# Splitting the first input projection into two contraction halves and re-placing the early weight loads

### Which function is being tuned?

```python
mod = (jax.nn.silu(cond) @ lp['w_mod'] + lp['b_mod'])[:, None, :]
sh1, sc1, g1, sh2, sc2, g2 = jnp.split(mod, 6, axis=-1)
u = h * (1.0 + sc1) + sh1
m, k, v, s_final = mixing_sublayer(u, lp, rope, ctx_k, ctx_v, s0)
...
proj = u @ lp['w_in']
```

### Which lines change?

The loads come in the order tile 0, tile 1, first input matrix, tile 2, tile 3, second input matrix, fifth tile. The first three tiles go to the EXTRA slots. The tiles' columns are reordered so that tiles 0 and 1 give the shift and scale of chunks 0 to 3, tiles 2 and 3 those of chunks 4 to 7. The first input matrix is loaded in two halves of the contraction, the second one behind tile 3. TensorE multiplies chunks 0 to 3 of the first piece between the tiles and chunks 4 to 7 after them, into the same banks. The transposes of the input are split in the same way, and ScalarE takes token tile 0, VectorE token tile 1, and both share tile 2. Of the dummy products three are left.

```diff
-MOD_COLS = (0, 1, 2, 3, 4, 5, 10, 11, 6, 7, 8, 9)
+MOD_COLS = (0, 2, 1, 3, 4, 5, 10, 11, 6, 7, 8, 9)
...
+FIRST_MODS = 2
+FIRST_IN_EXTRA = (0, 1, 3)
+USED_LATE = {("in", 0, 0): 2.5, ("w2", 0, 12): 1.5, ("in", 1, 0): 1.5,
...
-ORDER = [("mod", 0, i) for i in range(MOD_FIRST)]
+ORDER = [("mod", 0, i) for i in range(FIRST_MODS)] + [("in", 0, 0)] + [("mod", 0, i) for i in range(FIRST_MODS, MOD_FIRST)]
...
+    if _l == 0:
+        _at = ORDER.index(("in", 0, 1))
+        ORDER[_at - 1:_at + 1] = ORDER[_at], ORDER[_at - 1]
...
+        if n in FIRST_IN_EXTRA:
+            slot = RING + FIRST_IN_EXTRA.index(n)
...
+                    if (kind, l, i) == ("in", 0, 0):
+                        sp.wait_ge(cst_in, 16)
+                        sp.dma_start(dst[:, 0:k], src[:, 0:k]).then_inc(cst_in, 16)
+                        rest_of_first.append((dst[:, k:2 * k], src[:, k:2 * k], landed))
+                        return
...
+                    if (kind, l, i) == ("mod", 0, MOD_FIRST - 1):
+                        dst, src, landed = rest_of_first[0]
+                        sp.dma_start(dst, src).then_inc(landed, 16)
...
-                    for i in range(MOD_FIRST):
-                        keep_running(bank[0], (0, 0, 8, 5)[i])
-                        mod_rows(0, i, bank[0])
-                        mod_turn(0, i, 0, bank[1])
+                    for i in range(FIRST_MODS):
+                        mod_rows(0, i, bank[6])
+                        mod_turn(0, i)
+                        if i == 0:
+                            pe.wait_ge(x_in_s, 16 * NT)
+                            for t in range(NT):
+                                turn_x(0, t)
+                    keep_running(bank[6][:, DEC:], 3)
...
-                    pe.wait_ge(modt_cp, MOD_FIRST)
-                    keep_running(bank[0], 4)
-                    w = weights(0)
-                    for t in range(NT):
-                        first_piece(t, range(3))
+                    pe.wait_ge(cst_in, 32)
...
+                    pe.wait_ge(ua_up, 1)
+                    first_half(0, range(3))
+                    pe.wait_ge(ud_up, 1)
+                    first_half(1, (0,))
+                    mod_rows(0, 2, bank[6])
+                    pe.wait_ge(ud_up, 2)
                     for t in range(NT):
+                        turn_x(1, t)
+                    mod_turn(0, 2)
+                    first_half(1, (1, 2))
+                    mod_rows(0, 3, bank[6])
+                    first_half(2, (0,))
+                    mod_turn(0, 3)
+                    first_half(2, (1, 2))
+                    weights(0)
+                    for t in range(NT):
+                        second_half(t)
```

More of the change, by code:

```diff
@@ L59 @@
 IN_MODS_LATER = (0, 2, 3, 2, 0, 1)
-MOD_COLS = (0, 1, 2, 3, 4, 5, 10, 11, 6, 7, 8, 9)
+MOD_COLS = (0, 2, 1, 3, 4, 5, 10, 11, 6, 7, 8, 9)
 MOD_IN_FRONT = (12, 11)
 IN_DONE = (3, 18, 25, 32, 35, 41)
-USED_LATE = {("w2", 0, 12): 1.5, ("in", 1, 0): 1.5,
+FIRST_MODS = 2
+FIRST_IN_EXTRA = (0, 1, 3)
+USED_LATE = {("in", 0, 0): 2.5, ("w2", 0, 12): 1.5, ("in", 1, 0): 1.5,
              ("in", 0, 1): 1.5, ("in", 0, 2): 3.5, ("in", 0, 3): 1.5,
@@ L85 @@
     for _i in range(len(IN_COLS)):
-        ORDER += [("in", _l, _i)] if _l == 0 or _i >= EARLY_IN else []
+        ORDER += [("in", _l, _i)] if _i >= EARLY_IN else []
         ORDER += [("mod", _l, MOD_FIRST + i) for i in range(sum(_mods[:_i]), sum(_mods[:_i + 1]))
                   if _l == 0 or i >= TAIL_MODS]
+    if _l == 0:
+        _at = ORDER.index(("in", 0, 1))
+        ORDER[_at - 1:_at + 1] = ORDER[_at], ORDER[_at - 1]
     ORDER += [("mod", _l + 1, i) for i in range(MOD_FIRST)] if _l + 1 < DEPTH else []
@@ L103, in place_items @@
     for n, (kind, _, _) in enumerate(ORDER):
-        if kind in ("mod", "in", "out"):
+        if n in FIRST_IN_EXTRA:
+            slot = RING + FIRST_IN_EXTRA.index(n)
+        elif kind in ("mod", "in", "out"):
             slot, turn = min(range(RING), key=lambda i: last[i] + USED_LATE.get(ORDER[last[i]], 0) if last[i] >= 0 else i - RING), 0
@@ L128, in item_dmas @@
     kind, _, i = item
-    return 4 if kind == "out" else 7 if kind == "in" and i == 2 else 1 if kind == "over2" else 2
+    return 4 if kind == "out" else 7 if kind == "in" and i == 2 else 1 if kind == "over2" or item == ("in", 0, 0) else 2
 def landed_value(n):
@@ L483, in u_values @@
         def u_values(k, t):
-            by_dve = t + 1 if k == 0 else NT + k - 1 + (1 if t == NT - 1 else 0)
-            return NT * k + t + 1, by_dve
+            if k == 0:
+                return ((3, 2), (3, 3), (4, 4))[t]
+            return NT * k + t + 2, NT + k + (1 if t == NT - 1 else 0)
         def u_ready(eng, k, t):
@@ L697, in expert @@
                 return a[name][l, bass.ds(e, 1)].rearrange("o r n -> (o r) n")
+            rest_of_first = []
             n = 0
@@ L1274, in _, with turn_x @@
             for l in range(DEPTH):
-                pe.transpose(bank[l][:, 0:n_par(l)], rows[0:n_par(l), l, :],
+                pe.transpose(bank[6 + l][:, 0:n_par(l)], rows[0:n_par(l), l, :],
                              ident[0:n_par(l), 0:n_par(l)]).then_inc(head_mm, 1)
-            pe.wait_ge(x_in_s, 16 * NT)
-            for t in range(NT):
[L1279 to L1282, removed]
+            def turn_x(half, t):
+                for q in range(4):
+                    last = pe.transpose(bank[NT + t][:, tc(q)], h[:, t, tc(4 * half + q)], ident)
+                last.then_inc(head_mm, 1)
             for l in range(DEPTH):
@@ L1370, in _, with first_half, second_half @@
                 if l == 0:
-                    pe.wait_ge(modt_cp, MOD_FIRST)
-                    keep_running(bank[0], 4)
-                    w = weights(0)
-                    for t in range(NT):
-                        first_piece(t, range(3))
+                    pe.wait_ge(cst_in, 32)
+                    w = slot_view(PLACE["in", 0, 0])[:, 0:KT * IN_COLS[0][1]].rearrange("p (c n) -> p c n", c=KT)
+                    def first_half(t, ms):
+                        for m in ms:
+                            for c in range(KT // 2):
+                                pe.matmul(tiles_0[m][:, tc(t)], w[:, c, tc(m)], u[:, c, tc(t)], start=(t == 0 and c == 0), stop=False,
+                                          skip_group_check=True)
+                    def second_half(t):
+                        u_ready(pe, 0, t)
+                        for m in range(3):
+                            for c in range(KT // 2, KT):
+                                last = pe.matmul(tiles_0[m][:, tc(t)], w[:, c, tc(m)], u[:, c, tc(t)], start=False,
+                                                 stop=(c == KT - 1), skip_group_check=True)
+                            if t == NT - 1:
+                                last.then_inc(front_mm, 1)
+                    pe.wait_ge(ua_up, 1)
[4 more added lines that the diff above has]
+                    pe.wait_ge(ud_up, 2)
+                    for t in range(NT):
+                        turn_x(1, t)
[8 more added lines that the diff above has]
+                        second_half(t)
                 else:
@@ L1727, in parameters @@
                 act.wait_ge(head_mm, l + 1)
-                copy(par[:, l, 0:n_par(l)], bank[l][:, 0:n_par(l)]).then_inc(head_cp, 1)
+                copy(par[:, l, 0:n_par(l)], bank[6 + l][:, 0:n_par(l)]).then_inc(head_cp, 1)
             parameters(0)
@@ L1752, in mod_turned, with modulate_first @@
                      src[:, lo:lo + P].rearrange("p (m s) -> p m s", m=4)[:, :, 0:2]).then_inc(modt_cp, 1)
-            for i in range(MOD_FIRST):
-                mod_rows(0, i, bank[0])
-                mod_turned(0, i, 0, bank[1])
+            for i in range(FIRST_MODS):
+                mod_rows(0, i)
+                mod_turned(0, i)
             def affine(src, c, t, scale, bias):
                 return act.activation(u[:, c, tc(t)], src, ACT.Identity, scale=scale, bias=bias)
[L1762 to L1768, removed]
+            def modulate_first(half):
+                act.wait_ge(mod0_up, half + 1)
+                act.wait_ge(head_mm, DEPTH + NT * (half + 1))
+                for t in (0, 2):
+                    for c in range(4 * half, 4 * half + (4 if t == 0 else 2)):
+                        last = affine(bank[NT + t][:, tc(c % 4)], c, t, mod[:, 8 + c, stream(t):stream(t) + 1],
+                                      mod[:, c, stream(t):stream(t) + 1])
+                    last.then_inc(ua_up, 1)
+            modulate_first(0)
+            for i in range(FIRST_MODS, MOD_FIRST):
+                mod_rows(0, i)
+                mod_turned(0, i)
+            modulate_first(1)
             def front(l):
@@ L2174, in affine, with finish_first, modulate_first @@
                 return ts(u[:, c, tc(t)], src, scale, bias, ALU.mult, ALU.add)
[L2176 to L2181, removed]
+            def finish_first(half):
+                lo, hi = 4 * half, 4 * half + 4
```

(21 more changed lines are left out.)

### What did one profiled run look like?

The page is one execution under the profiler, slowest core; times in us unless marked ns, Lnnn a source line. Parts: engine busy times, 40 slices in busy tenths (PEclk is TensorE's granted clock), DMA queues, the critical chain, the costliest instruction groups (busy, mean ns, idle before and its releaser), DMA issues.

```text
span 1089.7 us, 28621 instructions
## 1 busy us (share of the span) xinstructions
PE 968.1 (89%) x12598; PEld 587.6 (54%) x12598; DVE 486.9 (45%) x1282; ACT 329.0 (30%) x766; POOL 125.4 (12%) x164
## 2 busy tenths in 40 slices
PE   4999998988979999998869999899998899999970
PEld 3866665777744653333257666567775465333320
DVE  0103776354664344432163347645566434433217
ACT  1231116545510322211233211464542042221124
POOL 1300000213000001232100000012300000111110
PEclk9999999999989999999979999899998999999995
DMA  9987645301084378999777666000104673899944
GB/s 350 358 238 262 234 144 224 127 4 50 4 244 182 134 252 313 387 373 369 267 270 218 237 215 211 4 3 4 50 5 130 219 270 113 295 377 383 382 165 167
DMA packets 144600, 224.44 MB, mean 206 GB/s; under 512 B 20732, under 2 KB 98793, under 8 KB 143648
## 3 DMA queue, kind: packets, MB, share of 16 engines
q1 hardware_dynamic: 131744, 185.61, 49.6%
q0 software_dynamic: 10592, 29.64, 7.4%
q10 hardware_dynamic: 2128, 7.21, 1.7%
HBM read 216.73 MB, written 21.14 MB: 218 GB/s over the span
## 4 chain that ended last, share of the span: by engine, by line
PE 40%; DVE 4%; ACT 2%; DMA 2%; issue 2%; SPq 0%; POOLq 0%; DVEq 0%; ACTq 0%
PE bank L1588 8%; PE bank L1312 5%; PE bank L1614 4%; PE bank L1486 4%; PE bank L1319 3%; PE bank L1081 1%; PE bank L1225 1%; PE bank L1071 1%; PE bank L1063 1%; PE bank L1366 1%; DMA region<-y_rows 1%; PE bank L1572 1%; DMA y_rows<-region,row_out 1%; PE bank L1128 1%; ACT region L1711 1%
## 5 line engine op out<-in xcount | busy, mean ns | idle before, releaser
L1711 ACT ACTIVATE region<-bank 128x512 f32<-128x512 f32 (+3 forms) x322 | 156.8, 512 | 207.2 <-PE bank L1614 73.8
L1588 PE MATMUL bank<-region 128*32 128x512 f32 x1152 | 169.6, 594 | 8.9 <-issue 6.3
L1588 PEld LDWEIGHTS bank<-region 128*32 128x32 f32 x1152 | 48.3, 110 | 110.4 <-issue 110.4
L1312 PE MATMUL bank<-u,ring 128*128 128x384 f32 x320 | 107.3, 490 | 0.0
L1486 PE MATMUL bank<-ring,u 128*128 128x512 f32 x192 | 86.5, 608 | 5.9 <-DVE u L2552 5.9
L1614 PE MATMUL bank<-ring,region 128*32 128x512 f32 x768 | 87.3, 595 | 1.4 <-ACT region L1711 1.4
L1312 PEld LDWEIGHTS bank<-u,ring 128*128 128x128 f32 x320 | 59.6, 190 | 39.8 <-issue 1.9
L1779 ACT ACTIVATE region<-bank 128x384 f32<-128x384 f32 x50 | 23.7, 491 | 169.5 <-PE bank L1312 96.7
L2685 DVE TENSOR_TENSOR region<-region,bank 128x256 f32<-128x256 f32 x24 | 10.1, 422 | 122.7 <-ACT region L2063 93.6
L1486 PEld LDWEIGHTS bank<-ring,u 128*128 128x128 f32 x192 | 37.0, 195 | 50.9 <-issue 43.9
L1319 PE MATMUL bank<-ring,u 128*128 128x384 f32 x192 | 63.8, 487 | 0.0
(11 more groups left out here) (328 smaller groups left out, 1541.2 us busy)
## 6 DMA issues: line engine op xcount, KB each, us to landing
ring<-in_w_mod SPq DMA_DIRECT2D x48, 1024.0 KB, 8.5
region<-in_moe_w SPq DMA_DIRECT2D x48, 1024.0 KB, 11.0
ring<-in_moe_w SPq DMA_DIRECT2D x48, 1024.0 KB, 12.2
ring<-in_w_in SPq DMA_DIRECT2D x20, 768.0 KB, 7.2
region<-g_rows POOLq DMA_DIRECT2D x4, 1024.0 KB, 5.2
region<-y_rows SPq DMA_DIRECT2D x4, 1024.0 KB, 8.2
ring<-in_w_in SPq DMA_DIRECT2D x12, 256.0 KB, 5.8
ring<-in_w_out SPq DMA_DIRECT2D x4, 768.0 KB, 8.0
```

The lines of the kernel that those rows point to most:

```text
L1312: last = pe.matmul(dst[:, 0:T], w[:, c, tc(m)], u[:, c, :], start=(c == 0), stop=(c == KT - 1))
L1588: last = pe.matmul(bank[p % 2][cols, :], xs[:, p % 2, c, cols], of[(p * P + CTILE * q) // CAP][:, c, :], start=(c == 0), stop=(c == KT - 1))
L1711: return act.activation(dst, src, ACT.Copy)
```

### How fast was the old version?

| what | value |
|---|---|
| time, median of 3 runs | 1092.79 us (1091.24 to 1093.57) |
| the profiled execution's own time | 1091.54 us |
| span of the profiled execution | 1089.7 us |
| TensorE matmul busy | 968.1 us (89%) |
| VectorE busy | 486.9 us (45%) |
| ScalarE busy | 329.0 us (30%) |
| DMA | 224.44 MB, mean 206 GB/s |

### Did it help?

Run time went up by 1.5%.

The changed kernel takes 1108.38 us (median of 4 runs, 1106.13 to 1113.87) against 1093.18 us for the kernel before in the same comparison: ratio 1.015, 95% interval 1.011 to 1.0191. It is slower by 15.2 us by the medians and some 16 us by the ratio. The profiled execution took 1109.32 us, with a span of 1107.5 us.

The account below looks back on a forecast made before the run. TensorE was taken as the bound from the first piece to 130 us. Up to 7 us freed at the start, less some 2 us waiting for the fifth tile, left about 4.5 us: 1088.3 us, range 1084.8 to 1091.8.

Parts of the forecast that it names:

- Half of the first piece runs while the third and fourth tiles land: At the start: one contraction half, 8.2 us, runs early; second half 40.5 to 48.7 us, freeing up to 7 us.
- The fifth tile lands near 51 us: Behind the second matrix: tile expected near 51 us, TensorE waits some 2 us, about 4.5 us of the gain remain.
- The sum: Transfer slices added: 13.8 MB moved by 39 us, 17.8 MB by 50 us, needed up to the fifth tile, without pooling bands.
- The stretches behind: After the start: bound by TensorE and slots it frees, so the shift of about 4.5 us should reach the end.
- The strongest way to the other side: Gaps between the first pieces: clock falls below 1.00, second half takes 8 us more, about 1096 us; slower given 0.10.

### Why was the prediction wrong?

The main cause of the slower kernel is the exchange of the second input matrix and the fifth modulation tile in the load order. It tips the placement of the loads in the ring slots: the seventh modulation tile is put into the second matrix's slot, its load is issued at 81.5 us instead of 69.8 us, and TensorE waits 8.1 us for it and then works at a granted clock of 0.52, which costs 1.6 us more. Three runs show it. The kernel before with only this exchange took 1.0101 times its time (1.006 to 1.0141; 11 us), with a wait of 8.0 us at the same tile. The changed kernel with the placement's surcharge altered, so that the seventh tile refills the sixth tile's slot again, came to 1.0015 times (0.9972 to 1.0059), without the wait. The changed kernel without the exchange, with the split and all else kept, came to 1.0014 times (0.9976 to 1.0052). So of the 15 us some 11 are the exchange by itself; the rest is taken up below.

The steps of the prediction, one by one:

- *Half of the first piece runs while the third and fourth tiles land; the second half starts near 40.5 us and ends near 48.7 us.* The times came out, at 40.48 and 48.76 us, partly by luck. The fourth tile was multiplied at 34.66 us, 1.2 us later than before and not 2 us, and from there to the second half it took 5.8 us and not 5 us. The two errors cancel.
- *The fifth tile lands near 51 us, TensorE waits some 2 us, and about 4.5 us remain.* The mechanism was right and its size was off. The tile landed at 55.3 us (issued at 37.09 us, 18.2 us to landing), when 20.1 MB had moved (364 GB/s over 55.3 us) and not 17.8 MB. The sum left out the pooling bands, 1.3 MB that the prediction itself said share the engines. With the bands loaded 20 us later, and the seventh tile in the sixth tile's slot, the fifth tile landed at 52.4 us, against 55.4 us with that slot alone. No run isolates the other 1.4 us, from 51 to 52.4 us. The wait was 6.6 us instead of 2.3 us (51 - 48.7), and the clock fell in it, so that the tile's product took 3.63 us instead of 1.95 us. Together 4.3 + 1.7 = 6.0 us: in place of 4.5 us won, 1.5 us were lost at 57 us.
- *The stretches behind are bound by TensorE and by slots that it frees, so the shift should reach the end.* This is the step that failed. It took it as given which slot each load goes into, though the diff changes the order from which they are worked out. Slots that TensorE frees were indeed the bound. Which slot each load waits for was not followed, and the seventh tile's load now waits for the second matrix instead of the sixth tile. At 93 us the loss was 11.3 us: 1.5 us from the fifth tile and 9.8 us from the seventh.
- *The strongest way to the other side is a clock that falls in the gaps, with 1096 us.* The clock did fall to 0.51, but not in the split start, where it stayed at 1.00 from 20 to 48.7 us. It fell in the two waits, and cost 1.7 and 1.6 us.

The Trainium skill bears on two of these points. Its page "DMA: Bandwidth & Descriptors", section "Issuing engines are not separate DMA queues", says that transfers started by different engines run on the same 16 DMA engines and interleave. The run with the bands loaded later agrees: the bands are issued by GpSimd and the tile by SyncE, and the tile's second load took 15.3 us to land without them in its way, against 17.7 and 18.2 us with them. Its page "TensorE: Matmul & The Clock Gate", section "What's actually happening", says that the idle array stands at 1.2 GHz and that activity lets it go to 2.4 GHz. The trace agrees: 0.51 and 0.52 in the stretches after the two waits, 1.00 behind them.

Even without these two waits the split had little to win. In the kernel before, the first full tile of the second matrix started at 57.41 us. With the split and the old order of loads, the last bytes that this tile needs landed at 55.2 us, with the transfers busy all the while (share 0.99 from 0 to 40 us, 1.06 from 40 to 60 us). So at most 2.2 us could be won without moving bytes, and that run won them and lost 1.7 us again to the fallen clock (7.12 us for the tile instead of 5.43 us).

What stays open is the last part. Between 170 and 235 us the loss of the profiled execution grew from 11.3 to 15.6 us, at a granted clock of 0.87 and 0.95 against 0.96 and 1.00. In the kernel before with the exchange alone, which reaches this stretch 10.5 us late, it hardly grew (11.1 us at 235 us). In the changed kernel with the seventh tile back in the sixth tile's slot it grew from 2.7 to 4.1 us. Single executions of the kernel before lie between 1084 and 1100 us, so a few us of it may be the scatter of this stretch. No run isolates it.

### What carries over to other kernels?

Where slots or buffers are assigned by a rule from the order of the loads, a change of that order is two changes: print the assignment before and after, and look for each load at what must finish before it may start. When the transfers are busy from the start, what a better overlap can win is bounded by the landing of the last byte that the next piece needs, counting what other queues move in that time; here, without moving any load, that was 2.2 us, whatever TensorE did ahead of it. A wait costs more than its length when the clock falls: here 6.6 and 8.1 us cost another 1.7 and 1.6 us.

### What did the runs show of the hardware?

A load of 1.3 MB (the pooling bands), issued on GpSimd's queue, held back a load of 2 MB (the fifth modulation tile) on SyncE's queue, which stood there behind other loads, by 2.4 to 2.9 us, although the bands were issued 5 us later (at 43.1 us, the tile at 37.7 us). In the run with the bands loaded later, the granted clock was still 1.00 in TensorE's wait of 3.8 us for that tile (48.7 to 52.4 us) and 0.53 in the stretch after it, and the tile's 64 products took 3.55 us. After the changed kernel's waits of 6.6 and 8.1 us they took 3.63 and 3.55 us at a granted clock of 0.51 and 0.52. After a wait of 1.2 us, in the kernel before with the exchange alone, the clock stayed at 1.00 and they took 1.96 us.
